# Slots' gates and token numbers of a mixture-of-experts stage: gate columns as stationary strips, slot rows streamed, sums turned by a copy and a selector matmul

## Reference, cut to what the change touches

Each of 512 tokens picks 4 of 32 experts. A token's gate and its number must reach the slot that it has in the expert's list.

## Time and profile before

| what | value |
|---|---|
| time, median of 3 runs | 2792.97 us (2787.06 to 2793.26) |
| the profiled execution: its own time, its span | 2790.05 us, 2788.4 us |
| PE (TensorE matmul) busy | 2686.3 us, 96% |
| DVE (VectorE) busy | 1209.0 us, 43% |
| ACT (ScalarE) busy | 559.2 us, 20% |
| POOL (GpSimd) busy | 187.1 us, 7% |
| chain that ended last, by engine | PE 87%, DVE 7%, DMA 3%, ACT 1% |
| granted TensorE clock, mean | 0.981 |

### The profile page before, as it was taken

The page is one execution under the profiler, slowest core; times in us unless marked ns, Lnnn a source line. Parts: engine busy times, 40 slices in busy tenths (PEclk is TensorE's granted clock), DMA queues, the critical chain, the costliest instruction groups (busy, mean ns, idle before and its releaser), DMA issues.

```text
span 2788.4 us, 36801 instructions
## 1 busy us (share of the span) xinstructions
PE 2686.3 (96%) x15089; PEld 1544.1 (55%) x15090; DVE 1209.0 (43%) x2135; ACT 559.2 (20%) x1070; POOL 187.1 (7%) x282
## 2 busy tenths in 40 slices
PE   7999999899999999999979999999999999999998
PEld 3555444444444444444445545555545577888887
DVE  5961253333333333333353356535124436565652
ACT  3313320001100111010032133324134401211101
POOL 3320110000000000000000023200000000000000
PEclk9999989999999999999999999999999999999999
DMA  7246586999999999999984200110110114122220
GB/s 246 72 152 219 195 306 252 407 404 399 399 400 399 400 399 399 392 395 399 400 309 171 91 0 31 53 61 31 46 61 16 46 61 146 65 91 76 98 84 31
DMA packets 194151, 571.74 MB, mean 205 GB/s; under 512 B 15037, under 2 KB 23716, under 8 KB 193956
## 3 DMA queue, kind: packets, MB, share of 16 engines
q1 hardware_dynamic: 188576, 554.66, 52.6%
q0 software_dynamic: 4640, 14.48, 1.7%
q10 hardware_dynamic: 772, 0.26, 0.0%
HBM read 563.09 MB, written 4.19 MB: 203 GB/s over the span
## 4 chain that ended last, share of the span: by engine, by line
PE 87%; DVE 7%; DMA 3%; ACT 1%; issue 1%; SPq 1%; DVEq 0%; ACTq 0%
PE psum_all L240 66%; PE psum_all L250 17%; PE psum_all L258 4%; DMA panels<-in_exp_w_gu 2%; DVE scratch L1344 1%; DMA panels<-in_ada_w 1%; SPq L217 1%; DVE hidden L2674 1%; DVE scratch L1401 1%; DVE panels L1344 0%; ACT scratch L2373 0%; DVE scratch L1413 0%; DVE resid L1806 0%; DVE panels L1401 0%; DVE scratch L4038 0%
## 5 line engine op out<-in xcount | busy, mean ns | idle before, releaser
L240 PE MATMUL psum_all<-panels,scratch 128*32 128x256 f32 (+4 forms) x6104 | 888.4, 471 | 8.6 <-issue 5.5
L240 PEld LDWEIGHTS psum_all<-panels,scratch 128*32 128x32 f32 (+2 forms) x6104 | 357.1, 129 | 480.5 <-issue 409.2
L240 PE MATMUL psum_all<-hidden,panels 128*128 128x512 f32 (+1 forms) x1088 | 480.2, 600 | 2.6 <-ACT hidden L509 2.4
L240 PEld LDWEIGHTS psum_all<-hidden,panels 128*128 128x128 f32 (+1 forms) x1088 | 197.7, 189 | 240.6 <-issue 230.7
L250 PE MATMUL psum_all<-panels 128*128 128x256 f32 x896 | 200.2, 379 | 0.1
L2674 DVE TENSOR_TENSOR hidden<-hidden,psum_all 128x512 f32<-128x512 f32 x264 | 163.4, 681 | 82.2 <-PE psum_all L240 82.2
L250 PEld LDWEIGHTS psum_all<-panels 128*128 128x128 f32 x896 | 170.4, 190 | 24.2 <-issue 1.0
L240 PE MATMUL psum_all<-scratch 128*64 128x128 f32 (+9 forms) x1284 | 157.2, 345 | 14.0 <-ACTq L4123 4.3
L250 PE MATMUL psum_all<-hidden,panels 128*128 128x256 f32 x720 | 164.2, 383 | 1.9 <-ACT hidden L509 1.7
L250 PEld LDWEIGHTS psum_all<-hidden,panels 128*128 128x128 f32 x720 | 138.2, 192 | 21.9 <-issue 3.0
L2656 DVE SCALAR_TENSOR_TENSOR y_low<-psum_all,scratch,y_high 128x512 fp32r<-128x512 f32 (+1 forms) x48 | 31.5, 656 | 266.7 <-ACT y_high L2627 266.7
(11 more groups left out here) (436 smaller groups left out, 2618.8 us busy)
## 6 DMA issues: line engine op xcount, KB each, us to landing
panels<-in_exp_w_gu SPq DMA_DIRECT2D x128, 2048.0 KB, 19.6
panels<-in_exp_w_down SPq DMA_DIRECT2D x64, 2048.0 KB, 19.2
panels<-in_w_in SPq DMA_DIRECT2D x17, 2048.0 KB, 8.9
panels<-in_w_mod SPq DMA_DIRECT2D x11, 2048.0 KB, 8.2
panels<-in_ada_w SPq DMA_DIRECT2D x14, 1024.0 KB, 7.3
panels<-in_ada_w SPq DMA_DIRECT2D x5, 2048.0 KB, 21.1
panels<-in_ffn_w_gate SPq DMA_DIRECT2D x5, 2048.0 KB, 7.8
panels<-in_ffn_w_up SPq DMA_DIRECT2D x5, 2048.0 KB, 7.7
```

The lines of the kernel that those rows point to most:

```text
L240: ins = self.pe.matmul(out, lhsT, rhs, start=start, stop=stop)
```

```diff
+            pick_r = over.enter_context(nc.sbuf_tensor("row_of_strip_in_r", [P, NE], F32R))
+            over.enter_context(nc.sbuf_tensor("under_rows", [P, T + NE], F32))
+            rows_r = over.enter_context(nc.sbuf_tensor("slot_rows_in_r", [P, 2, S], F32R))
...
+        strips_full, strips_copied = later(gla_dve, 2), later(gla_act, 3)
+
+        def slot_lists(u):
+
+            return 2 if UNITS[u][2] == 96 else 1
+
+        def pe_slot_strips(pe, mm, banks, u):
+
+            bank = banks.fill()
+            w = min(UNITS[u][0], NE - 8)
+            for i, slots_at in enumerate([sel_r[:, u % 2, :, :], sel_last][:slot_lists(u)]):
+                for t in range(TT):
+                    ins = mm(bank[32 * t:32 * t + 32, S * i:S * i + S], gate_r[:, t, w:w + 8, :].rearrange("p e c -> p (e c)").bitcast(F32),
+                             slots_at[:, t, :].bitcast(F32))
+            ins.then_inc(strips_full.sem, 1)
+            return bank
+
+        def pe_slot_columns(pe, mm, banks, u, bank):
+
+            at = 4 * (UNITS[u][0] - min(UNITS[u][0], NE - 8))
+            pe.wait_ge(strips_copied.sem, strips_copied.next(pe))
+            for i in range(slot_lists(u)):
+                ins = mm(bank[:, 4 * i:4 * i + 4], rows_r[:, i, :], pick_r[:, at:at + 4])
+            ins.then_inc(banks.full, 1)
+
+        def act_slot_rows(act, u):
+
+            act.wait_ge(strips_full.sem, strips_full.next(act))
+            n = slot_lists(u)
+            act.activation(rows_r[:, 0:n, :], psum[7][:, 0:n * S].rearrange("p (i s) -> p i s", s=S), ACT.Copy)\
+                .then_inc(strips_copied.sem, 1)
...
+            dve.tensor_copy(pick_r[:, :], of_part).then_inc(dve_done, 1)
...
-        def pe_expert_out(pe, mm, u):
+        def pe_expert_out(pe, mm, u, start):
...
                     mm.done(panels.used[s])
+                    if h == 0:
+                        start()
                 return
...
                 mm.done(panels.used[pair[1][0]])
+                start()
                 return
...
                 elif n == HALF and u != HOLDS:
                     ins.then_inc(panels.used[s], 1)
+                if h == 0:
+                    start()
...
                         pe.wait_ge(moe_i.free, moe_i.room())
-                        pe_slots(pe, mm, moe_i, u + 2)
+                        if u:
+                            held.append(pe_slot_strips(pe, mm, moe_i, u + 2))
+                        else:
+                            pe_slots(pe, mm, moe_i, u + 2)
...
+                def out_start():
+                    if 0 < u < N_UNITS - 2:
+                        pe_slot_columns(pe, mm, moe_i, u + 2, held.pop())
...
                         act.activation(sg[:, cc], gb[:, cc], ACT.Sigmoid, scale=ALPHA).then_inc(sig_ready.sem, 1)
+                if 0 < u < N_UNITS - 2:
+                    act_slot_rows(act, u + 2)
                 if u + 1 < N_UNITS:
                     act_turn_x(act, u + 1, 0)
...
+                if u:
+                    for c in range(2 if UNITS[u - 1][2] == 96 else 1):
+                        dve.tensor_scalar(tokens_r[:, c, :], iota_t, chunk_vals(u - 1, c)[1], None, ALU.is_equal)
                 if u + 2 < N_UNITS:
                     dve_slots(dve, moe_i, u + 2)
                 if u:
-                    for c in range(2 if UNITS[u - 1][2] == 96 else 1):
-                        dve.tensor_scalar(tokens_r[:, c, :], iota_t, chunk_vals(u - 1, c)[1], None, ALU.is_equal)
```

More of the change, by code:

```diff
@@ L364, in build @@
             gate_0 = over.enter_context(nc.sbuf_tensor("first_gates_in_r", [P, TT, 4], F32R))
+            pick_r = over.enter_context(nc.sbuf_tensor("row_of_strip_in_r", [P, NE], F32R))
+            over.enter_context(nc.sbuf_tensor("under_rows", [P, T + NE], F32))
+            rows_r = over.enter_context(nc.sbuf_tensor("slot_rows_in_r", [P, 2, S], F32R))
         ROUTE_AT = 8192 + 3 * D + 2 * NE + 4 * S
-        IOTA_AT = ROUTE_AT + 2 * T + 6 * S + 4 * TT * (NE + 1)
+        IOTA_AT = ROUTE_AT + 2 * T + 6 * S + 4 * TT * (NE + 1) + NE
         scratch = sb("scratch", [P, SCRATCH])
@@ L2137, in dve_route @@
             dve.wait_ge(dve_done, step.next(TT + 5))
+            dve.tensor_copy(pick_r[:, :], of_part).then_inc(dve_done, 1)
+            dve.wait_ge(dve_done, step.next())
             dve.sem_inc(router_dve.sem, 1)
@@ L2565, in pe_moe @@
                 pe_turn_x(pe, mm, 0, i)
+            held = []
             for u in range(N_UNITS + 1):
@@ L2601, in pe_moe @@
                 if u:
-                    pe_expert_out(pe, mm, u - 1)
+                    pe_expert_out(pe, mm, u - 1, out_start)
                 if u < N_UNITS:
```

## The result

The kernel after took 2799.51 us in the median of 18 runs (2796.82 to 2804.37); the kernel before took 2792.0 us (2786.37 to 2798.0, 18 runs). The ratio is 1.0028, 95% interval 1.0020 to 1.0036: 7.8 us slower (7.5 us between the medians). That is inside the forecast range and within 0.3% by its middle, though the interval reaches past it. The profiled execution took 2799.8 us with a span of 2798.2 us.

The account below looks back on a forecast made before the run. TensorE, busy 96% of the span, was taken as the bound: 18 us removed, 11.5, 4.5 and 5.5 us added, +3.5 us, with lost gains +5.2 us; 2798 or 2795 us by baseline, forecast 2796 us, range 2788 to 2803 us.

Parts of the forecast that it names:

- the copy on ScalarE and the late lists: Mixture stage: copy estimated at half a microsecond, columns at least 3 us after the strips; free unless TensorE waits.
- a second visit to TensorE: Column matmuls apart from the strips: 41 at 0.11 us, 4.5 us, plus 30 interruptions of a product, 5.5 us.
- The case in which each interruption costs 0.5 us: Slower outcome, for interruptions of a product in strips: 2806 us; chance of slower 0.21.
- the one with hidden switches: Faster outcome: strips at half of 0.045 us, switches hidden; 18 us go, 7.5 and 4.5 come, 2787 us; chance 0.07.
- Interruptions: Columns' matmuls breaking a product in strips: 4.5 us for 41 matmuls and 5.5 us for 30 switches in and back.
- switching in and back: At each interrupted product in strips: about 0.09 us in, the same back, 0.18 us in all, 5.5 us for 30.
- Strips: From unit 3: 164 slot matmuls removed, 18 us; 8 float32 instructions for each of 41 lists added, 11.5 us.
- Their own price, 0.28 us a list: 8 float32 instructions with 32 stationary columns, taken as 0.035 us each; 11.5 us for 41 lists.
- ten turns of one list: Turns where TensorE waited for ScalarE right behind the lists anyway, so the 0.17 us by which a list shortens is lost.

## Why the prediction was right, and which of its terms were off

The forecast was that TensorE sets the time, that the copy on ScalarE and the late lists cost nothing, and that a second visit to TensorE costs a little more than the strips save: +5.2 us, no change beyond 0.3%. The measured ratio is 1.0028 (1.0020 to 1.0036), +7.8 us. The direction and the mechanism held, and two terms of the sum were too kind to the change. Together they were 4.2 us too low; the time came out only about 2.5 us above the forecast +5.2 us because 1.8 us came back in a way that the sum didn't have, which is luck.

**The main cause of the 7.8 us is the interruption of the down product by the columns' matmuls.** With only that added to the kernel before (2792.04 us), one small full-width matmul (or two) between the product's halves (behind it in a unit with 32 slots) in 30 turns, the kernel took 2802.16 us, ratio 1.0043 (1.0029 to 1.0056). With the columns' matmuls moved out of the product to the shares, and the rest of the change kept, it took 2793.22 us, ratio 1.0006 (0.9997 to 1.0015). Per interruption the trace shows 0.35 us for one matmul (the product and what follows took 14.54 us instead of 14.19 us) and about 0.46 us for two. The case in which each interruption costs 0.5 us, with 2806 us, didn't come about, and neither did the one with hidden switches and 2787 us.

**Interruptions, forecast 10 us, measured 11.7 us.** They were taken as 0.11 us a matmul and 0.09 us each for switching in and back, 0.29 us for one. The trace has 0.30 us there and another 0.05 us at the pair behind it: 19 x 0.35 + 11 x 0.46 = 11.7 us. Both switches had the right size: the inserted matmul starts 0.53 us behind the last pair of the product, whose pace is 0.43 us, so 0.10 us to enter it; the product goes on 0.20 us behind its start, of which 0.11 us are the matmul's own, so 0.09 us back. What the sum lacked is the 0.05 us at the pair behind it, 1.5 us in 30 turns. The 19 and 11 are taken alike; turn by turn the traces have 0.45 to 0.47 us for one matmul inside a full-width product and 0.33 us for one behind a product with 32 slots.

**Strips, forecast a gain of 4.8 us, measured 2.3 us.** Their own price, 0.28 us a list, was right where two lists stand together (0.57 us for two, where the slot matmuls took 0.88 us); a single list takes 0.36 us where nothing behind it waits. And the same switch that was charged to the columns has to be paid when TensorE goes from the full-width bias or turning matmuls into strips: 0.43 us to the first strip, 0.34 us to the first slot matmul before. With it the 11 turns with two lists gain 0.21 us each, and the 19 with one gain nothing. The forecast had counted ten turns of one list in which TensorE waits for ScalarE right behind the list; the trace of the kernel before has 15, eleven of 0.22 us and four of 0.44 us, and in the other four the switch uses up the shorter list.

**What came back.** 11.7 less 2.3 us is 9.4 us, and the stage fell back by 7.7 us. Waits of TensorE for others from 390 to 1000 or 1400 us, the kernel before and after (us in total, times, longest), show where the rest is:

```profile
PE psum_all L240 <- issue: 3.9, 1, 3.9
...
PE psum_all L240 <- DMA panels<-in_exp_w_gu: 0.6, 2, 0.5
```

```profile
PE psum_all L240 <- DMA panels<-in_exp_w_gu: 2.7, 1, 2.7
```

The wait ahead of a product near 503 us, named as a weight panel in the kernel after and put down to nothing in particular ("issue") in the kernel before, fell from 3.9 to 2.7 us, and two shorter ones of 0.6 us went: 1.8 us of added work were paid with time in which TensorE had stood still. The forecast had no such term.

**The other engines.** That the copy and the late reading cost nothing in this change was right: TensorE's wait for ScalarE's copies is 7.1 us in the kernel after and 7.3 us before, in 19 places each, and its wait for VectorE is 2.6 us in both. The copy, estimated at half a microsecond, takes 0.26 us in the median. Later still it is no longer free: with the columns at the shares and the lists read behind the rounding remainder, TensorE waits 3.0 us more for VectorE, in four turns, and the kernel is the faster one all the same. The Trainium skill, in "TensorE: Matmul & The Clock Gate", section "LDWEIGHTS (loading the stationary operand)", states that a load takes time by the number of stationary columns and not by the rows. The runs agree for the columns: an inserted matmul cost 0.06 us with 64 and 0.11 us with 128 stationary columns, with 4 streamed columns in both. The number of rows was never changed, so they show nothing of that half.

**What stays open.** Why a float32 product needs 0.24 us to be left and entered again beyond the inserted matmul's own time isn't settled. It isn't the strips of the product: in the four turns whose down product is full-width, one inserted matmul cost 0.37 to 0.40 us at the step and 0.07 to 0.09 us behind it. And it isn't only a place inside a product: behind a product with 32 slots, with a full-width float32 product next, one matmul cost 0.33 us. At the shares, where it cost little, no float32 product stands on either side. Whether the other float type of the inserted matmul has a part in it wasn't tried.

## What to carry to other kernels

Price a small matmul by its place and not by its own duration: among the turning, bias and share matmuls one cost 0.03 us and two 0.12 us, and in the middle of a long float32 product one cost 0.35 us and two 0.46 us. A change that splits one visit to an engine into two has to earn the second visit in every turn; count each change of form on the way in as well as out, and count the gain only in turns in which nothing else ends the wait. Where starts can be compared between two traces, a sum per turn explains tenths of a per cent that busy times don't.

## What the runs showed of the hardware

- A break in a running float32 product with 64 slots costs about 0.24 us beyond the inserted work: 0.19 us at the inserted matmul (steps of 0.30 us with one and 0.41 us with two), and 0.05 us at the second pair behind it, alike at each interruption of the steady turns, with operands that lay ready long before.
- Sixteen float32 instructions with 32 stationary and 128 streamed columns in four strips pass in 0.57 us, less than eight matmuls with 128 stationary and 4 streamed columns (0.88 us, 0.11 us each); but entering the strips costs 0.09 us more, and eight alone take 0.36 us, which leaves no gain over four such matmuls.
- The same 64 instructions took 3.63 us at a granted clock of 1.00 and 6.20 us at a mean of 0.58, in a stretch ahead of which TensorE had waited 2.6 and 0.6 us in both executions: the spans of two single profiles can differ by 2.6 us from the clock alone, a third of the effect studied here.
